# Hybrid mixer and expert retrieval block: one tile projected in the front stage instead of two, and the later projections regrouped

### What does this kernel compute?

```python
def block(x, ...):                                    # x: (1, 1024, 1024)
    proj = rmsnorm(x) @ w_in                          # into channels of two head groups
    xbc, qkv = silu(conv4(proj[xbc])), silu(conv4(proj[qkv]))   # causal, 4 taps
    y_ssd = rmsnorm(ssd_chunked(xbc, ...) * silu(z))  # Mamba-2, state carried along the sequence
    y_gdn = rmsnorm(gated_delta(qkv, ...)) * silu(gate)
    x = x + concat(y_ssd, y_gdn) @ w_out
    h = rmsnorm(x)                                    # product-key experts:
    q = h @ w_q                                       # 8 heads x 2 halves, 128 keys each
    idx, gates = top16 of the sums of the two top16   # 128 picks for a frame
    act = gelu(einsum('td,tkd->tk', h, u_tab[idx]))   # 1024-wide rows of a table of 16384
    x = x + einsum('tk,tkd->td', gates * act, v_tab[idx])
    return rmsnorm(x)
```

### Which lines change?

The front projects one tile. In stage 0 all 128 U rows come before the mixer of tile 1, with 29 units for tiles 1 to 3 among them; 24 V rows follow, and then that mixer with 80 V rows beside it. Tiles 4 to 7 are projected in stages 1 and 2, in 58 sub-units of two tiles that share one load of weights by twos. Their frames fill four slots of the ring and the weights take a fifth, so that seven slots take rows in stages 1 and 2, and all twelve from stage 3. The later tiles begin more V rows ahead of their own stage.

```diff
-FIRST_TILES, PART_TILES = 2, 3
+FIRST_TILES, SECOND_TILES, PAIR_TILES = 1, 3, 2
+THIRD_TILE = FIRST_TILES + SECOND_TILES
+THIRD_TILES = TILES - THIRD_TILE
...
-LATE = (PARTS - 1) * UNITS
-UNITS_OF = {0: (0, UNITS)} | {1 + n: (UNITS + UNITS * n // 3, UNITS + UNITS * (n + 1) // 3) for n in range(3)}
+LATE = UNITS + UNITS * THIRD_TILES // PAIR_TILES
+def unit_of(n):
+    return n if n < UNITS else (n - UNITS) // 2
+def tiles_of(n):
+    return (FIRST_TILES, SECOND_TILES) if n < UNITS else (THIRD_TILE + (n - UNITS) % 2 * PAIR_TILES, PAIR_TILES)
+UNITS_OF = {0: (0, UNITS), 1: (UNITS, UNITS + UNITS), 2: (UNITS + UNITS, LATE)}
...
-AHEAD = [48] + [40] * (TILES - 2) + [0]
+AHEAD = [104, 88, 72, 56] + [44] * (TILES - 5) + [0]
+FIRST_AHEAD = 24
...
 def with_units(seq, ends, e):
     first, to = UNITS_OF[e]
     total = len([item for item in seq if item[0] in "UV"])
-    if e == 0:
-        groups = [(first, EARLY, 1, PICKS - 15, 8, 11), (EARLY, to, PICKS + 4, total - 4, 5, 4)]
-    else:
-        groups = [(first, to, 16, total - 16, 8, 13)]
+    begin, end, pieces, taps, turn = (1, PICKS + FIRST_AHEAD - 12, 1, 7, 10) if e == 0 else (16, total - 16, 2, 3, 5)
...
 def expert_sequence(e):
+    if e == 0:
+        pick(PICKS)
+        seq += coefficients() + begin_sums()
+        for v in range(0, FIRST_AHEAD, 2):
+            seq += with_spreads(v, 0)
+        ends.append(len(seq))
+        v = FIRST_AHEAD
+        for n in range(2, SEGMENTS + 2):
+            while v < FIRST_AHEAD + (AHEAD[0] - FIRST_AHEAD) * (n - 1) // (2 * SEGMENTS) * 2:
+                seq += with_spreads(v, 0)
+                v += 2
+            if n == SEGMENTS - 8:
+                seq += [("M", 0, -1)]
+            ends.append(len(seq))
...
-    if e == FEW_STAGES:
-        CYCLE, count = [*range(FEW, SLOTS), *((count + j) % FEW for j in range(FEW))], 0
+    elif e == 1:
+        FIRST_USES = uses[WEIGHTS_SLOT]
+        cycle, count = [j for k in range(FEW) if (j := (count + k) % FEW) != WEIGHTS_SLOT], 0
+    elif e == UNIT_STAGES:
+        cycle, count = [*range(WEIGHTS_SLOT, SLOTS), *(cycle[(count + k) % len(cycle)] for k in range(len(cycle)))], 0
...
@@ front_stage
-    W_BUFS = 4
+    W_BUFS = 5
...
-                    pool.dma_start(ch_scr[u, :, P:FIRST], mixed[:, u % 2, P:]).then_inc(ch_stored[u % 2], 16)
-                    pool.dma_start(part["frames_out"](1, 1, u), frames[:, u % 2:u % 2 + 1, 0:width(u)]).then_inc(tok_stored[u % 2], 16)
...
@@ tile_stage
         def unit_bank(n):
-            return y_ps[:, n % 2] if n < EARLY else b_bank[:]
+            return bank[:, n % 2] if n < UNITS else b_bank[:]
+        def unit_frames_in(n, k):
+            return hn[:, k] if n < UNITS else hn_third[:, k, (n - UNITS) % 2 * PAIR:((n - UNITS) % 2 + 1) * PAIR]
         def unit_weights(n):
-            flat = b_w[n % 2 if n < UNITS else 0]
+            flat = b_w[n % 2] if n < UNITS else ring[:, WEIGHTS_SLOT]
...
             def body(m, e):
+                if e == 0:
+                    run_units(e)
                 if m is not None:
-                    if m >= FIRST_TILES and (m - FIRST_TILES) % PART_TILES == 0:
-                        all_stored((1 + (m - FIRST_TILES) // PART_TILES) * UNITS)
+                    if m == FIRST_TILES:
+                        all_stored(UNITS)
+                    if m == THIRD_TILE:
+                        all_stored(LATE)
```

More of the change, by code:

```diff
@@ L85, with columns_of, load_of @@
 N_CONST = 13
-def stored_before(by, u, last, each=16):
-    return each * len([n for n in range(u % 2, last, 2) if by(n % UNITS)])
-LATE = (PARTS - 1) * UNITS
-LATE_TURNED = [len([n for n in range(u) if by_token(n % UNITS)]) for u in range(LATE + 1)]
-LATE_CONVS = [len([n for n in range(u) if n % UNITS < CONVS]) for u in range(LATE + 1)]
-UNITS_OF = {0: (0, UNITS)} | {1 + n: (UNITS + UNITS * n // 3, UNITS + UNITS * (n + 1) // 3) for n in range(3)}
+LATE = UNITS + UNITS * THIRD_TILES // PAIR_TILES
[3 more added lines that the diff above has]
+    return (FIRST_TILES, SECOND_TILES) if n < UNITS else (THIRD_TILE + (n - UNITS) % 2 * PAIR_TILES, PAIR_TILES)
+def columns_of(n):
+    return tiles_of(n)[1] * P
+def load_of(n):
+    return n if n < UNITS else UNITS + (n - UNITS) // 2
+LOADS_OF_UNITS = load_of(LATE - 1) + 1
+LATE_TURNED = [len([n for n in range(u) if by_token(unit_of(n))]) for u in range(LATE + 1)]
+LATE_CONVS = [len([n for n in range(u) if unit_of(n) < CONVS]) for u in range(LATE + 1)]
+UNITS_OF = {0: (0, UNITS), 1: (UNITS, UNITS + UNITS), 2: (UNITS + UNITS, LATE)}
 LEVELS = [1 << n for n in range(7)]
@@ L174 @@
 PIECES = 4
-EARLY = CONVS
 def with_units(seq, ends, e):
@@ L181, in with_units @@
     total = len([item for item in seq if item[0] in "UV"])
-    if e == 0:
-        groups = [(first, EARLY, 1, PICKS - 15, 8, 11), (EARLY, to, PICKS + 4, total - 4, 5, 4)]
-    else:
-        groups = [(first, to, 16, total - 16, 8, 13)]
+    begin, end, pieces, taps, turn = (1, PICKS + FIRST_AHEAD - 12, 1, 7, 10) if e == 0 else (16, total - 16, 2, 3, 5)
     points = []
[L187 to L191, removed]
+    for n in range(first, to):
+        at = begin + (end - begin) * (n - first) // (to - first)
+        points += [(at + j // pieces, n, (f"B{j}",)) for j in range(PIECES)]
+        points += [(at + (PIECES - 1) // pieces, n, "Q"), (at + taps, n, "KZ"), (at + turn, n, "DY")]
     points.sort(key=lambda p: p[0])
@@ L222, in pick, with coefficients, begin_sums @@
         u = to
+    def coefficients():
+        return [("G", 0, 0)] + [("V", n, 1) for n in range(P - TAIL, P)] + [("C", 0, 0)]
+    def begin_sums():
+        return [("D_T", 0, 0), ("H", 0, -1), ("E", 0, 0), ("F", 0, 1), ("R", 0, 0), ("E", 1, 0)]
+    if e == 0:
[12 more added lines that the diff above has]
+            ends.append(len(seq))
+        assert v == AHEAD[0]
+        seq, ends = with_units(seq, ends, e)
+        seq += [("T", 0, -1)]
+        there = [0 <= e - age < TILES for _, _, age in seq]
+        return [item for item, is_there in zip(seq, there) if is_there], [sum(there[:end]) for end in ends]
     begun = AHEAD[e - 1] if 0 < e <= TILES else 0
@@ L238, in expert_sequence @@
     assert (u, v) == (PICKS, P - TAIL)
-    seq += [("G", 0, 0)] + [("V", n, 1) for n in range(P - TAIL, P)] + [("C", 0, 0)]
+    seq += coefficients()
     ends.append(len(seq))
-    seq += [("D_T", 0, 0), ("H", 0, -1), ("E", 0, 0), ("F", 0, 1), ("R", 0, 0), ("E", 1, 0)]
+    seq += begin_sums()
     ends.append(len(seq))
@@ L278 @@
         SLOT[kind, n, e - age], TURN[kind, n, e - age] = j, uses[j]
+FREED = {j: min(n for (key, n) in TURN.items() if SLOT[key] == j and n > (FIRST_USES if j == WEIGHTS_SLOT else 0)) for j in range(WEIGHTS_SLOT, SLOTS)}
 def scope(nc):
@@ L298, in scope, with front_stage @@
     return ctx, sb, ps, sem
-def front_stage(nc, A, part, fixed, keep, ch_scr, hn_scr, w_out, w_q, ring, wq_loaded, consts_loaded, tok_stored, last_stored):
+def front_stage(nc, A, part, fixed, keep, ch_scr, hn_scr, w_out, w_q, ring, wq_loaded, consts_loaded):
     ctx, sb, ps, sem = scope(nc)
-    W_BUFS = 4
+    W_BUFS = 5
     with ctx:
@@ L319, in take @@
             return view(arena[:, at:at + n], *shape)
-        hn = [take(KD, FIRST), None, view(late[:, (TILES + 1) * D:(TILES + 1) * D + KD * PART], KD, PART)]
+        hn = [take(KD, FIRST), None, view(late[:, (TILES + 1) * D:(TILES + 1) * D + KD * THIRD], KD, THIRD)]
         ident = fixed["ident"]
@@ L346, in front_stage @@
         w_out_src = A["w_out"].rearrange("l (k p) d -> p (l k) d", p=P)
-        ORDER = [*range(FIRST_TILES), *range(FIRST_TILES + PART_TILES, TILES), *range(FIRST_TILES, FIRST_TILES + PART_TILES)]
-        BETWEEN = FIRST_TILES + PART_TILES
+        ORDER = [*range(FIRST_TILES), *range(THIRD_TILE, TILES), *range(FIRST_TILES, THIRD_TILE)]
+        BETWEEN = FIRST_TILES + THIRD_TILES
         def norm_after(u):
-            return FIRST_TILES + u // 3 if u % 3 == 1 and u < 3 * PART_TILES else None
+            return FIRST_TILES + u // 3 if u % 3 == 1 and u < 3 * THIRD_TILES else None
         def width(u):
@@ L365, in first_tile, with silu_out @@
             return arena[:, at:at + width(u)]
+        def silu_out(u):
+            return arena[:, TOK + (u - CH_FIRST) * P:TOK + (u - CH_FIRST + 1) * P] if by_channel(u) else mixed[:, u % 2]
         def mixed_free(eng, u):
@@ L556, in weigh @@
                 tile = ORDER[i]
-                j, t = (0, tile) if tile < FIRST_TILES else (1 + (tile - FIRST_TILES) // PART_TILES, (tile - FIRST_TILES) % PART_TILES)
+                j, t = (0, tile) if tile < FIRST_TILES else (2, tile - THIRD_TILE)
                 nc.vector.tensor_tensor(hn[j][:, :, t * P:(t + 1) * P], x_turned[i % 2][:], over_free(w_col[:], P),
@@ L613, in view, with tile_stage @@
     return flat.rearrange(f"p ({' '.join(names)}) -> p {' '.join(names)}", **dict(zip(names[1:], shape[1:])))
```

(69 more changed lines are left out.)

109 lines of the change are left out of this document (33 added, 76 removed).

### Where does the old version spend its time?

One profiled execution on the slowest core, in us unless ns is written; L12 is line 12 of the kernel. 1 busy time (PEld: TensorE's weight loads), 2 busy tenths in 40 slices (PEclk: granted clock), 3 DMA queues, 4 the chain that ended last, 5 costly groups with the idle time before them and its releaser, 6 DMA issues.

```text
span 3244.7 us, 27456 instructions
## 1 busy us (share of the span) xinstructions
PE 2491.4 (77%) x9080; PEld 1026.2 (32%) x9080; DVE 2030.2 (63%) x4748; ACT 539.6 (17%) x1185; POOL 1959.5 (60%) x2094
## 2 busy tenths in 40 slices
PE   7995888868886888857887678757785777766798
PEld 6763554224331343223331232213221322111111
DVE  4438787667577765866567766866586757655400
ACT  3342542112120212211120000100010001000000
POOL 1103334566666666666666677767776777777775
PEclk9997999989998999989999799979997999777899
DMA  7415888899999999999999999999999999999998
GB/s 255 158 57 212 294 277 310 322 395 385 380 393 393 397 376 388 381 396 380 374 389 387 407 409 409 410 404 409 409 403 400 408 410 398 410 409 409 401 407 348
DMA packets 355213, 1181.05 MB, mean 364 GB/s; under 512 B 41968, under 2 KB 72304, under 8 KB 354816
## 3 DMA queue, kind: packets, MB, share of 16 engines
q0 software_dynamic: 296368, 1078.14, 84.7%
q1 hardware_dynamic: 57552, 96.97, 8.6%
q10 hardware_dynamic: 1152, 4.19, 0.3%
HBM read 1157.20 MB, written 21.42 MB: 363 GB/s over the span
## 4 chain that ended last, share of the span: by engine, by line
POOL 27%; DMA 27%; PE 24%; issue 10%; DVE 5%; ACT 2%; SPq 0%; ACTq 0%; POOLq 0%; DVEq 0%
POOL ring L932 27%; DMA ring<-in_peer_v_dram,picks_T 14%; DMA ring<-in_peer_u_dram,picks 10%; PE y_psum L1014 8%; PE b_bank L968 4%; PE tile_psum L1146 2%; DVE ring L1399 2%; PE y_psum L968 2%; PE tile_psum L1167 2%; DMA arena<-zgs_scr 1%; PE tile_psum L1110 1%; PE tile_psum L1109 1%; PE tile_psum L1091 1%; DMA res<-in_w_units_dram 1%; DVE arena L1506 1%
## 5 line engine op out<-in xcount | busy, mean ns | idle before, releaser
L1399 DVE CUSTOM_DVE_ANT_0 ring<-ring,h_psum 128x1024 f32<-128x1024 f32 x1024 | 1236.1, 1219 | 743.2 <-DMA ring<-in_peer_u_dram,picks 727.1
L1014 PE MATMUL y_psum<-ring,spread 128*32 128x512 f32 x4096 | 1332.0, 659 | 377.9 <-DMA ring<-in_peer_v_dram,picks_T 375.4
L932 POOL DMA_INDIRECT ring<-in_peer_u_dram,picks x1024 | 967.5, 945 | 669.5 <-issue 251.3
L932 POOL DMA_INDIRECT ring<-in_peer_v_dram,picks_T x1024 | 968.0, 945 | 484.8 <-issue 262.7
L1014 PEld LDWEIGHTS y_psum<-ring,spread 128*32 128x32 f32 x4096 | 267.8, 115 | 1328.4 <-DMA ring<-in_peer_v_dram,picks_T 786.9
L1167 PE MATMUL tile_psum<-w_q,arena 128*128 128x512 f32 x512 | 223.5, 594 | 2.9 <-ACT arena L1348 2.9
L968 PE MATMUL b_bank<-ring 128*128 128x384 f32 (+1 forms) x544 | 196.2, 504 | 0.7 <-ACT final_row L1241 0.7
L1257 ACT COPY spread<-zero 128x8 f32<-128x8 f32 (+1 forms) x104 | 21.6, 208 | 714.0 <-PE y_psum L1014 642.7
L1167 PEld LDWEIGHTS tile_psum<-w_q,arena 128*128 128x128 f32 x512 | 96.5, 190 | 125.6 <-issue 120.1
L968 PEld LDWEIGHTS b_bank<-ring 128*128 128x128 f32 (+1 forms) x544 | 99.6, 190 | 94.4 <-issue 46.1
L1146 PE MATMUL tile_psum<-w_out,arena 128*128 128x512 f32 x256 | 116.8, 600 | 0.2 <-ACT arena L1341 0.2
(11 more groups left out here) (245 smaller groups left out, 2290.4 us busy)
## 6 DMA issues: line engine op xcount, KB each, us to landing
ring<-in_w_units_dram SPq DMA_DIRECT2D x42, 512.0 KB, 6.8
ring<-in_peer_u_dram,picks POOLq DMA_INDIRECT x1024, 10.6
ring<-in_peer_v_dram,picks_T POOLq DMA_INDIRECT x1024, 10.2
arena<-in_w_units_dram SPq DMA_DIRECT2D x28, 512.0 KB, 3.9
ring<-in_w_q_T_dram SPq DMA_DIRECT2D x16, 512.0 KB, 3.5
res<-in_w_units_dram SPq DMA_DIRECT2D x14, 512.0 KB, 5.7
arena<-tok_scr SPq DMA_DIRECT2D x7, 768.0 KB, 9.3
w_q<-in_x_dram SPq DMA_DIRECT2D x8, 512.0 KB, 10.2
```

The costliest lines, as they stand in the source:

```text
L932: pool.indirect_dma_start(ring[:, j], None, tables[kind], bass.IndirectOffsetOnAxis(ap=at, axis=0)).then_inc(filled[j], 16)
L1014: last = nc.tensor.matmul(y_ps[quad * STEPS:(quad + 1) * STEPS, half], lines[:, quad, at:at + STEPS], ring[:, j, half * BANK:(half + 1) * ...
L1399: nc.vector.tensor_tensor_reduce(out=ring[:, j], in0=ring[:, j], in1=h_ps[:], scale=1.0, scalar=0.0, op0=ALU.mult, op1=ALU.add, accum_out= ...
```

### How fast was the old version?

| | |
|---|---|
| Time, median of 3 runs | 3248.02 us (3247.1 to 3248.04) |
| Time of the profiled execution | 3246.83 us |
| Span of the profile | 3244.7 us |
| Mean granted TensorE clock | 0.905 of full speed |
| Busy share PE / DVE / ACT / POOL | 77% / 63% / 17% / 60% |
| First gather of a U row | 278.5 us |
| First gather of a V row | 573.5 us |
| Projection matmuls of the front | 13.2 to 134.5 us |
| Gathers | 2048, 1078.14 MB |
| Chain that ended last | POOL 27%, DMA 27%, PE 24%, issue 10%, DVE 5% |

### What happened to the run time?

Slower: a run takes 4.1% more time than it did.

The changed kernel takes 3379.65 us (median of 8 runs, 3372.57 to 3391.83) against 3248.14 us for the kernel before: ratio 1.0407, 95% interval 1.039 to 1.0424. It is 132 us slower. I forecast slower, 3266 us, with a range up to 3300 us: the side was right, the size was not.

The account below looks back on a forecast made before the run. The prediction took the DMA engines to bound the kernel from about 590 us on, with a PE-bound front. Front -25, stage 0 +37, stores +10, slots +4, fuller start -8 gave +18 us: 3266 us, range 3222 to 3300.

Parts of the forecast that it names:

- stages 1 and 2 stay bound by the DMA engines, and cost 14 us more: Stages 1 and 2: one tile more of unit stores, about 10 us of DMA, plus 4 us for seven slots.
- 8 us given back "for a fuller start elsewhere": Outside the named stages: a fuller start elsewhere was claimed to take 8 us off the time.
- 25 us off the front: Front, taken as PE-bound: units of 128 columns at nearer 2.9 us instead of 3.8 save 25 us.
- Stage 0 loses 37 us, for the mixer of tile 1 can't hide below the U rows: Stage 0: mixer estimated at 175 us beside 80 V rows; about 82 us idle against 45, so 37 us lost.
- The way to the other side: Stage 0: VectorE free of U rows, mixer of tile 1 takes 140 us, not 175; time 3231 us; faster had chance 0.30.
- Four us for seven slots instead of eight: Stages 1 and 2: seven ring slots cost 4 us more, given partly back by twelve slots in stage 3.
- TensorE nears its limit in stages 1 and 2: Stages 1 and 2: V rows, mixer and 29 sub-units keep PE busy 346 us in some 365.

### Why the forecast had the side right and the size wrong

**The main cause.** The change is 132 us slower because tiles 4 to 7 need 58 projection sub-units in two stages where the kernel before had 29 units in three, and each sub-unit is a serial chain of about 14 us (one bank, one buffer, a table load, store landings) that fits neither beside its successor nor into its place of seven gathers, some 10 us. TensorE, VectorE and ScalarE execute in a fixed order, so they stood at the chain's items while gathered rows lay ready: VectorE waited 141 us at the taps in the first of the two stages, against 1 us before, GpSimd waited 113 us for VectorE to free a slot, against 16, and the DMA share there fell from 1.00 to 0.85. With 29 of the 58 sub-units left out (the mixers of tiles 6 and 7 read the frames of tiles 4 and 5) the kernel took 3260.9 us: 119 of the 132 us were gone, of which some 11 are stores left out; VectorE still waited 79 us at the taps in that stage, but in 11 times and not 24, and the DMA share was 0.96. With the same work and the turned frames in a buffer of their own, so that no sub-unit waited for a store, it took 3343.8 us, 36 less; with that and the projection, taps and turn of each sub-unit stretched from five gathers to seven, 3398.4 us, 54 more. The length of the chain alone moves the time both ways.

**The step that failed: stages 1 and 2 stay bound by the DMA engines, and cost 14 us more.** That the DMA engines bind from about 590 us to the end is true of the kernel before; it failed when carried over to the changed one. I asked of stages 1 and 2 only whether TensorE's busy time fits (346 us in some 365) and added 10 us of stores and 4 for the slot. Busy time was in fact no issue: TensorE had 313 us in a stage of 452. What I put at nothing, without a reason, was the latency of one sub-unit, from projection to the copy of its frames, held against the distance between two of them. All its parts were in the trace before: projection, table loads, taps, and stores that take 6 us and more. The term came as +14 us and was 101 us of idle DMA.

**8 us given back "for a fuller start elsewhere".** No row stood behind this term. What the trace shows is another gain: the stage after the two has no projection left and twelve slots, and takes 1.34 us a gather where the kernel before took 1.46, some 32 us less; part of that is projection work that only moved forward.

**25 us off the front.** Right in direction, too small. The first gather went from 278.5 to 236.8 us, 42 us earlier. From 13 us to the start of the first mixer it was 83 us instead of 126, or 2.9 us a unit instead of 4.3. The 2.9 us was my own figure, and right; but I took it from 3.8 us, the busy time of a unit's matmuls before, and not from the 4.3 us that a unit really took, and 29 x (4.3 - 2.9) gives 41.

**Stage 0 loses 37 us, for the mixer of tile 1 can't hide below the U rows.** Right in mechanism, 48 us measured. With the stretch of U rows first (283 us, I had 255), the DMA idled 37 us there and 64 us in the turn and the mixer. The mixer took 156 us beside its 80 V rows, between my 175 and the 140 of the other side.

**The way to the other side: the mixer takes 140 us.** It came half way there, and with front and stage 0 nearly cancelling (42 won, 48 lost) the kernel would have been near its old time, as the run with half of the sub-units was. That it lost was settled elsewhere.

**Four us for seven slots instead of eight.** Too small. In the kernel before, one slot less in three stages cost 41 us (3288.1 us). In two stages that is up to some 30 us, though it can't be added to the chain's loss: with half of the sub-units and seven slots the whole kernel was only 13 us over the time before.

**TensorE nears its limit in stages 1 and 2.** Not the cause. The kernel before with its 29 late units in two stages instead of three had TensorE 333 us busy in 408, a DMA share of 0.99, and took 3238.0 us, 10 less than before.

**A wait that looked like a cause.** TensorE stood 37 us at the start of stage 1 for the first weights. With that load requested earlier the kernel took 3374.6 us, 5 us less and inside the scatter: part of the wait went over to the input of the mixer, 17 us.

**What stays open.** How the 119 us split between ScalarE's table loads, the trips between engines and the single bank was not separated; only the stores were (36 us). Two rivals within the chain were not tried: taps placed further behind the end of the projection (two gathers in every form of the changed kernel, five before), and a second slot for the weights (their loads are 7% of the chain that ended last in stage 1, and only the first was moved). The remainder of the DMA account, about 25 us beyond idle time, was not traced either.

A store of 128 KB from the frames took 5.6 us from issue to landing in stages 1 and 2 of the changed kernel. The Trainium skill, "DMA: Bandwidth & Descriptors", section "Anatomy of one DMA — SWDGE (gpsimd) path", gives a fixed part of about 2.0 us, most of it the receipt of the write, plus bytes / 436e9. For 128 KB that would be 2.3 us, an estimate by that page, and for another path, since GpSimd issues there and SyncE here. The trace comes near such a figure only where gathers pause: seven stores of 192 KB between 420 and 519 us took 2.3 us (median), and from 480 us on no gather was issued there and the DMA share was 0.35. Beside running gathers a store took more than twice the estimate.

### What carries over to other kernels?

When work is cut into more and narrower pieces behind one buffer, sum the latency of one piece through all engines and stores, and hold it against the distance between two pieces; the busy time of each engine says nothing of it. In engines that run a fixed order, a chain that does not fit stops the work that shares the order, even while its data lies ready, and moving its items later without a second buffer made it worse here. Look for the engine whose wait changed its releaser between the two profiles, not for the longest single wait, and then test how often that wait can be borne: here half as many of them, each as long, left the DMA engines nearly full.

### What did the runs show of the hardware that I had not expected?

- One slot of eight in the gather ring cost 9 to 20 us a stage (DMA share 1.00 to 0.97), though a gather landed in 7.0 to 7.4 us in those stages of the kernel before and one was issued every 1.46 us.
- Halving the columns of the front's 29 projection units, from 256 to 128, saved a third of their time: 83 us from 13 us to the first mixer instead of 126. Weight loads (PEld) were busy 61 of the 83 us, PE 64.
- A store of 128 KB took 5.6 us from issue to landing beside gathers; stores of 192 KB took 2.3 us where the gathers paused.
- The granted TensorE clock was lower where TensorE stood idle more: 0.83 in the stretch of U rows and projections (197 us busy in 283) and 0.85 in stage 1 (313 in 452), against 0.97 in the turn and the mixer between them (170 in 199). Each is a mixture of the two levels, 1.2 and 2.4 GHz.
